# Idle products of ones and identity on TensorE at its longer waits in a two-block transformer kernel

**Profile.** One profiled execution on the slowest core, in us unless ns is written; L12 is line 12 of the kernel. 1 busy time (PEld: TensorE's weight loads), 2 busy tenths in 40 slices (PEclk: granted clock), 3 DMA queues, 4 the chain that ended last, 5 costly groups with the idle time before them and its releaser, 6 DMA issues.

```text
span 2493.8 us, 38600 instructions
## 1 busy us (share of the span) xinstructions
PE 2294.9 (92%) x14854; PEld 1690.2 (68%) x14854; DVE 1775.2 (71%) x3451; ACT 1051.8 (42%) x2069; POOL 339.1 (14%) x534
## 2 busy tenths in 40 slices
PE   7999998899999799899999999999899998998997
PEld 3778876645887699744454677774677775667775
DVE  5986887587837888725757777774788875748995
ACT  4222222234231444422234344442577763446884
POOL 0111110100000111000201333330121210001220
PEclk9999999999999999999998999999899999999998
DMA  8565652432226488411011000001389982126995
GB/s 333 205 235 205 227 201 102 166 111 92 92 85 219 168 286 284 158 59 68 34 43 43 2 3 3 3 2 43 129 313 342 327 292 98 51 85 215 338 340 196
DMA packets 114919, 386.46 MB, mean 155 GB/s; under 512 B 20144, under 2 KB 22320, under 8 KB 114480
## 3 DMA queue, kind: packets, MB, share of 16 engines
q1 hardware_dynamic: 76496, 275.81, 31.2%
q0 software_dynamic: 34848, 95.47, 11.2%
q10 hardware_dynamic: 3392, 12.72, 1.3%
HBM read 389.16 MB, written 26.21 MB: 167 GB/s over the span
## 4 chain that ended last, share of the span: by engine, by line
PE 37%; DVE 12%; DMA 9%; ACT 5%; issue 3%; POOL 1%; DVEq 0%; ACTq 0%; SPq 0%; POOLq 0%
PE ps L144 35%; DMA RG<-in_w 7%; DVE moe0wl L156 2%; PE ps L147 2%; DVE moe1wl L156 2%; DMA AR<-in_a 1%; DVE f2wl L156 1%; ACT moe0wh L153 1%; DVE acc L164 1%; ACT moe1wh L153 1%; DVE H L164 1%; ACT f2wh L153 1%; DMA moe0back<-moe_outs 0%; DVE X L164 0%; POOL rwWU L156 0%
## 5 line engine op out<-in xcount | busy, mean ns | idle before, releaser
L144 PE MATMUL ps<-H,RG 128*128 128x256 f32 (+2 forms) x1088 | 357.8, 490 | 14.0 <-ACT H L153 14.0
L164 DVE SCALAR_TENSOR_TENSOR acc<-AR,cs,acc 128x512 f32<-128x512 f32 x420 | 295.5, 748 | 43.0 <-DMA AR<-in_a 39.7
L144 PEld LDWEIGHTS ps<-H,RG 128*128 128x128 f32 (+1 forms) x1088 | 205.5, 193 | 150.0 <-issue 132.8
L156 DVE TENSOR_TENSOR moe0wl<-RG,moe0wh 128x1024 fp32r<-128x1024 f32 x144 | 173.8, 1222 | 44.9 <-ACT moe0wh L153 38.3
L153 ACT ACTIVATE moe0wh<-RG 128x1024 fp32r<-128x1024 f32 x144 | 151.0, 1060 | 77.2 <-DMA RG<-in_w 45.8
L203 POOL DMA_DIRECT2D AR<-in_a x152 | 81.1, 534 | 670.0 <-DVE acc L164 580.3
L156 DVE TENSOR_TENSOR moe1wl<-RG,moe1wh 128x1024 fp32r<-128x1024 f32 x120 | 144.6, 1222 | 22.3 <-ACT moe1wh L153 18.9
L153 ACT ACTIVATE moe1wh<-RG 128x1024 fp32r<-128x1024 f32 x120 | 126.0, 1060 | 45.7 <-DMA RG<-in_w 27.5
L144 PE MATMUL ps<-f1hh,f1wh 128*128 128x512 f32 x352 | 140.2, 398 | 4.8 <-DVE f1hl L156 4.8
L144 PE MATMUL ps<-f1hh,f1wl 128*128 128x512 f32 x352 | 137.9, 392 | 0.0
L144 PE MATMUL ps<-f1hl,f1wh 128*128 128x512 f32 x352 | 137.9, 392 | 0.0
(11 more groups left out here) (637 smaller groups left out, 5688.7 us busy)
## 6 DMA issues: line engine op xcount, KB each, us to landing
RG<-in_w SPq DMA_DIRECT2D x524, 512.0 KB, 4.9
AR<-in_a POOLq DMA_DIRECT2D x152, 512.0 KB, 4.0
moe0back<-moe_outs ACTq DMA_DIRECT2D x4, 1024.0 KB, 9.0
CT<-in_consts ACTq DMA_DIRECT2D x1, 2546.0 KB, 14.1
X<-in_x ACTq DMA_DIRECT2D x1, 2048.0 KB, 12.0
moe_rows<-moe0ht POOLq DMA_DIRECT2D x4, 512.0 KB, 5.3
moe1back<-moe_outs ACTq DMA_DIRECT2D x2, 1024.0 KB, 5.8
X<-in_ctx ACTq DMA_DIRECT2D x1, 1024.0 KB, 5.5
```

The costliest lines, as they stand in the source:

```text
L144: return Silent() if self.e is None else self.e.matmul(out, lhs, rhs, start=start, stop=stop, skip_group_check=True)
L156: return Silent() if self.e is None else self.e.tensor_tensor(out, a, b, op)
L164: return Silent() if self.e is None else self.e.scalar_tensor_tensor(out=out, in0=a, scalar=s, in1=b, op0=op0, op1=op1)
```

**Old kernel.**

| | us |
|---|---|
| median of 3 runs (2482.72 to 2494.51) | 2490.39 |
| profiled execution, its own time | 2495.53 |
| its span | 2493.8 |
| TensorE busy | 2294.9 (92%) |
| VectorE busy | 1775.2 (71%) |
| ScalarE busy | 1051.8 (42%) |
| mean granted clock of TensorE | 0.966 |

**Reference program.**

```python
def rmsnorm(x, g):
    x32 = x.astype(jnp.float32)
    y = x32 * lax.rsqrt(jnp.mean(x32 * x32, axis=-1, keepdims=True) + EPS)
    return (y * g.astype(jnp.float32)).astype(x.dtype)

def swiglu(h, w_in, w_out):
    gate, up = jnp.split(h @ w_in, 2, axis=-1)
    return (jax.nn.silu(gate) * up) @ w_out

def ada_pre(z, g, shift, scale):
    return rmsnorm(z, g) * (1 + scale) + shift

def ada_post(z, y, g, gate, w):
    return z + w * gate * rmsnorm(y, g)
...
        h = ada_pre(x, norm_pre[l, 0], m[0], m[1])
        x = ada_post(x, swiglu(h, ffn1_w_in[l], ffn1_w_out[l]), norm_post[l, 0], m[2], 0.5)
...
            oc, ol = mixer_ab(hc, hl, row, col, need_ctx, prm)
...
        xl = xl + ga1_l * ol
        hl = modulate(rmsnorm_2(xl, norm2_g[l]), sh2_l, sc2_l)
        xl = xl + ga2_l * moe_ffn(hl, moe_prm)
```

**Change tried.** A helper `warm(e, n)` takes the next PSUM bank, waits until it is free, and issues n float32 products of the 128x128 matrix of ones with the 128x128 identity into it; nobody reads the result. Where `kept` is given, the products go to unused columns of a bank that is in use. It is called at 23 places of the execution, with 286 products in all. No other work is removed or moved.

```diff
+    def warm(self, e, n, kept=None):
+        if kept is not None:
+            for _ in range(n):
+                e.matmul(kept, self.C("ones"), self.C("ident"), False, False)
+            return
+        self.warmed += 1
+        key = ("warm", self.warmed)
+        ps = self.banks.take(key)
+        for tok in self.banks.free(key):
+            e.wait_ge(*tok)
+        for _ in range(n):
+            e.matmul(ps[:, 0:P], self.C("ones"), self.C("ident"), True, True)
+        self.banks.done(key)
...
@@ class Post, pe
         if self.own:
+            self.g.warm(e, self.warms[0])
             for k in range(KT):
                 self.sums.add_pe(e, k)
+        if not self.own:
+            self.g.warm(e, self.warms[0])
         self.sums.total_pe(e)
         if self.after is not None:
+            self.g.warm(e, self.warms[1])
             for k in range(KT):
                 self.after.add_pe(e, k)
...
@@ class Ffn, pe
         self.pre.pe(e)
+        self.g.warm(e, self.warms)
         self.glu.pe(e)
...
@@ class Mixer1, pe
+        g.warm(e, 22)
         self.q.pe(e, [], 2, self.pre.each)
...
         self.hgrn.pe(e, self.level_pe, self.state_pe)
+        g.warm(e, 9)
         self.norm.pe(e)
...
@@ class MixerAb, pe
         self.pre.pe(e)
+        self.g.warm(e, 15)
         self.mla.pe(e, self.rwkv)
...
@@ class Experts, pe
         ins.then_inc(*p.up("logits"))
+        g.warm(e, (6, 11)[self.l])
         self.rows_pe(e, 0)
...
         ins.then_inc(*p.up("scores"))
+        if self.l == 0:
+            g.warm(e, 7)
         self.rows_pe(e, 1)
+        if self.l == 1:
+            g.warm(e, 9)
         self.count_pe(e)
...
             else:
+                g.warm(e, 7)
                 self.back_pe(e, out)
+                g.warm(e, 7)
...
@@ class Experts, lead_pe
         if k == 2:
+            self.g.warm(e, (10, 7)[self.l])
             self.owner_pe(e)
...
@@ class Experts, last_pe
         ws.end()
+        if self.l == 1:
+            g.warm(e, 18, got[KT - 1][:, 256:256 + P])
...
@@ class Plan
+        self.ffn1.warms, self.ffn1.post.warms = 17, (12, 23)
+        self.mixer1.post.warms = (9, 15)
+        self.ffn2.warms, self.ffn2.post.warms = 21, (9, 16)
```

More of the change, by code:

```diff
@@ L349, in __init__ @@
         self.nc, self.dram, self.outer = nc, dram, outer
-        self.flags, self.counters = [], []
+        self.flags, self.counters, self.warmed = [], [], 0
         CL, ncst = const_layout()
@@ L394, in again @@
     def again(self):
+        self.warmed = 0
         for f in self.flags:
@@ L1025, in __init__ @@
         self.gain, self.j, self.w, self.after = gain, j, w, after
+        self.warms = (0, 0)
         self.own = sums is None
@@ L1974, in __init__ @@
         self.post = Post(g, S, "post", ada, self.Y, c0, c1, gain, j, 0.5, sums, after)
+        self.warms = 0
     def pe(self, e):
         self.pre.pe(e)
+        self.g.warm(e, self.warms)
         self.glu.pe(e)
```

**After the run.** Change in run time: -0.77%.

The changed kernel takes 2468.23 us (median of 7 runs, 2467.15 to 2472.29) against 2487.36 us for the kernel before (7 runs, 2475.51 to 2499.56). The ratio is 0.9923 with a 95% interval of 0.9894 to 0.9952, so it is faster, by 19 us. The profiled execution took 2469.69 us; its span is 2467.9 us. Against the span of before, 2493.8 us, that is 25.9 us, because the profiled execution of before lay above its median.

A forecast was written before the change was run, and what follows sets the result against it. The prediction took TensorE to bound most of the kernel, busy 92% of the span and partly at a slow clock. Its terms summed as 2490 - 28 + 8 = 2470 us; it predicted 2471 us, between 2457 and 2486 us.

The forecast's parts named there:

- That a wait costs more than its own length: At 1061.31 us, behind 3.68 us of idleness, the 24 products' 23.20 us include about 2.4 us lost to the slow clock.
- That the idle products fit into the waits: At the sites, 15 products take 3.3 us of a 3.68 us wait; 12 and 18 fit 2.98 and 4.37 us.
- The loss side of 8 us: Set against the gain: products outlasting waits, a bank not yet free, time passing to the norm's chain on VectorE and ScalarE.
- The gain side of 28 us: Over the whole kernel, half of the slow time that TensorE bounds comes back, some 28 us as an estimate.
- the gain of near 5 us put at 686 us: At 686 us, where TensorE ran alone at a clock of 0.50, near 5 us was to come back.
- 1 to 3 us behind each of about 13 of the 23 sites: Behind about 13 of the 23 sites, 1 to 3 us each was to come back, part of the 28 us.
- That little would come back where VectorE is as busy as TensorE: Where VectorE was as busy, as at 832 us, little was to come back; no size given.
- The way to a slower kernel: At half clock 15 products take 6.6 us in a 3.68 us wait; end near 2510 us; slower by over 0.5%: chance 0.05.
- the forecast of 20 us: Over the whole kernel, a gain of 28 us less a loss of 8 us, from 2490 to 2470 us.

**Why the prediction was right, and where its terms were not.**

The main cause of the gain is TensorE's clock. In the kernel before, TensorE stood idle for 3 to 5 us at each norm between two layers, waiting for VectorE and ScalarE; its granted clock then was 0.50 (1.2 GHz) for the first microseconds of the next layer, where TensorE is what sets the pace. Idle products in those waits keep the clock at 1.00 (2.4 GHz). With every call of the helper kept and only its products left out, the kernel took 2487.39 us against 2468.23 us with them, and the kernel before took 2485.13 and 2487.36 us in the two measurements. In the profiled executions the time at half clock was 170 us before, 149 us without the products (2 x 0.030 x 2484.0) and 94 us with them. In the median of all runs of each it was 164, 164 and 74 us (clocks of 0.967, 0.967 and 0.985).

- **That a wait costs more than its own length, because the work behind it runs at half clock: right.** The 16 products that open the first mixer took 9.28 us behind 5.18 us of idleness and 7.15 us behind 22 idle products, from almost the same start. Over the whole kernel TensorE was busy at half clock for 137.5 us before, 116.7 us without the products and 79.1 us with them (sums over windows of 2 us, an estimate). Half of the differences to the last is 29 and 19 us; the spans differ by 25.9 and 16.1 us. The Trainium skill, "TensorE: Matmul & The Clock Gate", section "HAM oscillation — how this bites in real kernels", describes compute that starts cold after each wait and takes the extra time as the half-clock time times one half. By that rule, as an estimate, the 76 us less at half clock would be worth 38 us; the two traces show 25.9 us. The rule is thus an upper bound here, as TensorE was busy in only 58 of these 76 us.
- **That the idle products fit into the waits: right, but for the first.** An idle product was priced at 0.22 us, and 15 of them were to fit into a wait of 3.68 us. A product measures 0.223 us (22 of them in 5.07 us, the last with its latency). Behind most sites 0.03 to 0.73 us of the wait are left. At one site of the last expert layer 7 products from 2227.92 us leave 2.21 us, and the clock in the window from 2232 to 2234 us is 0.50. The first site is the miss, as the fence of its products below shows.
- **The loss side of 8 us: not refuted in size.** It stood for overrun, for banks that are not yet free, and for time that passes to VectorE and ScalarE. Taking the banks without a product costs 2.3 us by the medians (2487.39 against 2485.13 us) and 6 us by the ratio of 1.0025, whose interval reaches from 2.5 to 10 us. Only the first site overruns by much, and that is caught up by 329 us, where a product of the first layer starts at 329.41 us in the changed kernel and at 329.35 us in the one without the products. What passes to VectorE and ScalarE was not measured by itself.
- **The gain side of 28 us: near in size, with 5 us of it in the wrong place.** The products bring 19 us by the medians (2487.39 against 2468.23 us) and 25 us by the ratios to the kernel before (1.0025 against 0.9923). The step that failed is the gain of near 5 us put at 686 us. That stretch at half clock lies inside the gated scan, 50 us ahead of the nearest site, and it is still there after the change, at 684 us. What the stretch costs was about right, that the change gives it back was not: the kernel with products in the first block alone issues the same instructions up to there, had no such stretch in its profiled execution, and took 736.27 - 449.31 = 287.0 us from the mixer's first product to the norm behind the scan, against 739.39 - 448.34 = 291.1 us in the changed kernel. That is 4.1 us for 10 us at half clock, which the change does not give back. The two groups of products of the scan that carry most of it stand in the next fence. What was put at 1 to 3 us behind each of about 13 of the 23 sites holds: 9.28 - 7.15 = 2.1 us at the first mixer, and the 19 to 25 us in all are 1.5 to 1.9 us for each of 13.
- **That little would come back where VectorE is as busy as TensorE: right.** At the start of the second feed-forward layer the clock went from 0.51 to 1.00, and TensorE then was busy for 1.62 us of 2.00 beside VectorE's 1.98.
- **The way to a slower kernel, by idle products that don't hold the clock and outlast the waits: did not come.** The mean clock rose from 0.966 to 0.981 in the profiled executions. That outlasting the waits costs time is real: with twice the products the kernel takes 2502.07 us, slower than before by 0.7%, at a mean clock of 0.985.

The products inside the gated scan, in the changed kernel:

```profile
684.40 3.78 PE L144 MATMUL ps<-hgq,hgk 128*128 128x128 f32 x16 [0.81 <-DVE hgsc L176]
689.00 3.71 PE L144 MATMUL ps<-hgq,hgk 128*128 128x128 f32 x16 [0.81 <-DVE hgsc L176]
```

and in the kernel with products in the first block alone:

```profile
684.67 2.05 PE L144 MATMUL ps<-hgq,hgk 128*128 128x128 f32 x16 [0.81 <-DVE hgsc L176]
687.53 2.05 PE L144 MATMUL ps<-hgq,hgk 128*128 128x128 f32 x16 [0.82 <-DVE hgsc L176]
```

The first site in the changed kernel, in the timeline and in a window of 2 us:

```profile
36.76 5.85 PE L144 MATMUL ps<-CT 128*128 128x128 f32 x34
42.36 0.48 PE L144 MATMUL ps<-f1hh,f1wh 128*128 128x512 f32 x1
```

```profile
36.00:38.00 2.00, 2.00 (x11) 2.00 (x11) 0.89 (x4) 0.00 (x0) 0.00 (x0) 0.50 1.07 439
```

The clock was already at 0.50 when these 17 products began, so they took 5.85 us in place of 3.8. The layer's first product starts at 42.36 us; it was 40.38 us before. At the sites behind the first layer and at the first mixer idle products held a clock that was full; here it had already fallen, and they outlasted the wait.

So the forecast of 20 us came out (the whole change measures 19.1 us), by the mechanism that was forecast. That the number came within 1 us is partly luck: about 5 us of the gain stood at a place that no site reached, and the loss that was taken off, 8 us, was a guess of which the runs show 2 to 10 us.

**What to carry to other kernels.**

Look for waits of TensorE of some 3 to 5 us behind which it runs unbroken while the other engines have little to do, and read the granted clock in small windows there: between the two traces 76 us at half clock went away and 26 us, about a third, came off the time; between the medians of all runs it was 90 us and 19 us, about a fifth. Give each site the number that ends just inside its wait: half of it gave 8 us of 19 (against the kernel with no product), twice of it turned the gain into a loss of 17 us against the kernel before. Where the clock has already fallen ahead of the wait, fewer fit: 17 products took 5.85 us in place of 3.8 us at the first site here.

**What the runs showed of the hardware that was not expected.**

- An idle stretch need not be long. With half of the products, 2.57 us of idleness behind 2.62 us of idle products was followed by 16 products in 8.83 us in place of 7.15, at a clock of 0.53 in the window from 452 to 454 us.
- The scatter of the kernel comes down with the time: 2475.94 to 2499.89 us over 25 runs before, 2467.15 to 2472.29 us over 7 runs after. In the 25 runs the time goes with the clock: the shortest had a mean clock of 0.973 and the longest one of 0.962, which is 56 us more at half clock (2 x 0.038 x 2498.1 against 2 x 0.027 x 2474.2) for 24 us. The place of the stretches at half clock differs from one execution to the next. By the granted clock, the one inside the gated scan was in two of six profiled executions, before and after the change, and in none of the four experiments, although that code is the same in all of them. What decides it there was not tried. The changed kernel also has slow stretches with no counterpart in the trace of before, as at 856 and 1020 us.
